# Two token halves, with each half's mixer woven slot by slot beside the other half's FFN stages

## The edit

The change is a rewrite of the whole kernel.

- The tokens are cut into two halves: half 0 has the first 1024 prompt tokens, half 1 the other 1024 and the 64 sample tokens. The FFN takes half 0 in tiles of 512, half 1 in tiles of 384, 384 and 320.
- Everything is feature-major, x and y too (the host reorders them and the weights). The FFN's output comes out feature-major, and a norm sums squares over features by a matmul with ones; there are no transposes of x.
- The FFN of one half (8 stages, `FST`) has one half's X on chip; between stages X goes to DRAM and comes back.
- On every engine two instruction streams are merged in a fixed order by `weave`: the slots of a mixer of one half and the units of FFN stages of the other half. Each has 4 of the 8 PSUM banks.
- A mixer is a pipeline of ticks: in tick T (10 slots in HGRN, 13 in GLA) the front part (projections, decay) belongs to block T, the scores and states to block T-1, the end to T-2.
- The state updates' results are kept in a row of buffers and converted by one ACT copy.
- All FFN weights are read once per half, so twice in all; mixer weights twice instead of five times.

The merging, the FFN on PE, the HGRN mixer on PE and ACT, and the order of the windows:

```diff
+HTOK = [1024, 1088]
+FT = [[(0, 512), (512, 512)], [(0, 384), (384, 384), (768, 320)]]
+BLK = [[(0, 512), (512, 512)], [(0, 512), (512, 512), (1024, 64)]]
...
+FST = [(0, 0, 0, 1, "in", "xd"), (1, 0, 0, 1, "in", "xd"), (0, 1, 0, 3, "xd", ""), (0, 0, 1, 4, "", "xd"),
+       (1, 1, 0, 3, "xd", ""), (1, 0, 1, 4, "", "xd"), (0, 1, 1, 6, "xd", "y"), (1, 1, 1, 6, "xd", "y")]
...
+def weave(m, f, nm, nf):
+    done = 0
+    for k in range(nm):
+        next(m, None)
+        upto = (k + 1) * nf // nm
+        while done < upto:
+            next(f, None)
+            done += 1
+    for _ in m:
+        assert False, "more slots than counted"
+    for _ in f:
+        assert False, "more units than counted"
...
+        X = sb("X", [128, 8, 1088])
+        H = [sb("HA", [128, 8, 1024], BF16), sb("HB", [128, 8, 1088], BF16)]
+        aT = sb("aT", [128, 11, 1088], BF16)
...
+        def pe_ffn(e, fs):
+            hf = FST[fs][0]
+            for g in range(2):
+                for jl in range(11):
+                    i = fs * 22 + g * 11 + jl
+                    for t, (t0, n) in enumerate(FT[hf]):
+                        p = p_idx(fs, g, jl, t)
+                        if g == 0 and jl == 0:
+                            h_ready_f(e, fs, t)
+                        if t == 0:
+                            e.wait_ge(ld_wi[i % NWI], 16 * (i // NWI + 1))
+                        for k, done in ((0, ffG), (1, ffU)):
+                            G = g_in(fs, g, jl, t) + k
+                            if G >= 4:
+                                e.wait_ge(*FREE[G - 4])
+                            for c in range(8):
+                                m = e.matmul(PS[G % 4][:, 0:n], lhsT=Wi[i % NWI][:, k, c, :], rhs=H[hf][:, c, t0:t0 + n], start=(c == 0), stop=(c == 7))
+                            m.then_inc(done.at(p, "m"), 1)
+                        yield
+                for d in range(8):
+                    i = fs * 16 + g * 8 + d
+                    for t, (t0, n) in enumerate(FT[hf]):
+                        if t == 0:
+                            e.wait_ge(ld_wo[i % NWO], 16 * (i // NWO + 1))
+                        if d == 0:
+                            e.wait_ge(*ffM.v(p_idx(fs, g, 10, t), "m"))
+                        G = g_out(fs, g, d, t)
+                        e.wait_ge(*FREE[G - 4])
+                        for jl in range(11):
+                            m = e.matmul(PS[G % 4][:, 0:n], lhsT=Wu[i % NWO][:, jl, :], rhs=aT[:, jl, t0:t0 + n], start=(jl == 0), stop=(jl == 10))
+                        m.then_inc(ffO.at(o_idx(fs, g, d, t), "m"), 1)
+                        yield
+            for t, (t0, n) in enumerate(FT[hf]):
+                G = g_ss(fs, t)
+                e.wait_ge(*FREE[G - 4])
+                e.wait_ge(*sqA.v(O_SQ[fs] + 7 * nt_of(fs) + t, "m"))
+                for c in range(8):
+                    m = e.matmul(PS[G % 4][:, 0:n], lhsT=ones[:, :], rhs=H[hf][:, c, t0:t0 + n], start=(c == 0), stop=(c == 7))
+                m.then_inc(ssP.at(S_BASE[fs] + t, "m"), 1)
+                yield
...
+        def x_store(e, fs):
+            hf, _, _, _, _, dst = FST[fs]
+            for t, (t0, n) in enumerate(FT[hf]):
+                e.wait_ge(*fnD.v(S_BASE[fs] + t, "c7"))
+                e.dma_start(out=(yout if dst == "y" else xd)[hf][:, :, t0:t0 + n], in_=X[:, :, t0:t0 + n]).then_inc(st_x, 16)
+        NSX = [sum(nt_of(j) for j in range(fs + 1) if FST[j][5]) for fs in range(NFS)]
+        def sp_ffn(e, fs):
+            hf, _, _, _, src, _ = FST[fs]
+            if fs > 0 and FST[fs - 1][5]:
+                x_store(e, fs - 1)
+                e.wait_ge(st_x, 16 * NSX[fs - 1])
+            if fs > 0 and src:
+                if src == "xd":
+                    e.wait_ge(st_xs, 16 * sum(OU_NB[:{2: 1, 4: 2, 6: 3, 7: 4}[fs]]))
+                for t, (t0, n) in enumerate(FT[hf]):
+                    e.dma_start(out=X[:, :, t0:t0 + n], in_=(xin if src == "in" else xd)[hf][:, :, t0:t0 + n]).then_inc(ld_x[t], 16)
+            for _ in range(f_units(fs)):
+                yield
...
+        def pe_hg(e, hf):
+            h_ready_m(e, hf)
+            take_over(e, ("n0", "ou0")[hf])
+            for T in range(10):
+                it, ic, io, fr, co, fi = hg_tick(hf, T)
+                h, b = divmod(T, 2)
+                bc = (T - 1) % 2
+                t0 = b * 512
+                yield
+                if fr:
+                    if fi:
+                        e.wait_ge(*hcA.v(io, "g"))
+                    elif co:
+                        e.wait_ge(*hfA.v(it - 1, "q"))
+                    proj(e, ("f", hf, h), hf, t0, 512, PJ).then_inc(hfP.at(it, "f"), 1)
+                if fi:
+                    e.wait_ge(*hcA.v(io, "sq"))
+                    e.wait_ge(*hcD.v(io, "s7"))
+                    e.matmul(PC2, lhsT=ones[:, :], rhs=SQ, start=True, stop=True).then_inc(hcP.at(io, "sq"), 1)
+                yield
+                yield
+                iv = hf * 4 + (h // 2) * 2 + b
+                val = fr and h % 2 == 0
+                if val:
+                    e.wait_ge(*hfA.v(it, "th"))
+                    wv(e, ("v", hf, h // 2))
+                    vproj(e, hf, t0, PJ).then_inc(hvP.at(iv, "v0"), 1)
+                yield
+                if co:
+                    e.wait_ge(*hcD.v(ic, "ke"))
+                    if fi:
+                        e.wait_ge(*hcD.v(io, "s7"))
+                    for ti in range(4):
+                        m = e.transpose(out=PC1b[:, ti * 128:(ti + 1) * 128], in_=KE[:, ti * 128:(ti + 1) * 128], identity=ident[:, :])
+                    m.then_inc(hcP.at(ic, "kt"), 1)
+                    if fi:
+                        e.wait_ge(*hoD.v(io, "on"))
+                    for ti in range(4):
+                        c0 = ti * 128
+                        m = e.matmul(PC0[:, c0:c0 + 128], lhsT=KI[:, c0:c0 + 128], rhs=QD[:, c0:c0 + 128], start=(ti == 0), stop=True, skip_group_check=True)
+                    m.then_inc(hcP.at(ic, "sc"), 1)
+                yield
+                if val:
+                    e.wait_ge(*hvA.v(iv, "v0"))
+                    vproj(e, hf, t0 + 256, PJ).then_inc(hvP.at(iv, "v1"), 1)
+                yield
+                if co:
+                    e.wait_ge(*hcA.v(ic, "kt"))
+                    hv = ((T - 1) // 2 % 2) * 128
+                    if T <= 2:
+                        e.wait_ge(*hvA.v(hf * 4 + T - 1, "v1"))
+                    for cc in range(2):
+                        for ti in range(4):
+                            m = e.matmul((PC1, PC2)[cc][:, ti * 128:(ti + 1) * 128], lhsT=KEt[cc * 64:cc * 64 + 64, ti * 128:(ti + 1) * 128],
+                                         rhs=VT[cc * 64:cc * 64 + 64, bc, ti, hv:hv + 128], start=(ti == 0), stop=True, skip_group_check=True)
+                        m.then_inc(hcP.at(ic, "u%d" % cc), 1)
+                yield
+                if fr:
+                    if val:
+                        e.wait_ge(*hvA.v(iv, "v1"))
+                    else:
+                        e.wait_ge(*hfA.v(it, "th"))
+                    proj(e, ("q", hf, h), hf, t0, 512, PJ).then_inc(hfP.at(it, "q"), 1)
+                yield
+                yield
+                if co:
+                    e.wait_ge(*hcD.v(ic, "sm"))
+                    e.wait_ge(*hcA.v(ic, "hc"))
+                    for ti in range(4):
+                        c0 = ti * 128
+                        e.matmul(PC0[:, c0:c0 + 128], lhsT=VT[:, bc, ti, hv:hv + 128], rhs=STm[:, c0:c0 + 128], start=True, stop=False, skip_group_check=True)
+                        for cc in range(2):
+                            q0 = c0 + cc * 64
+                            m = e.matmul(PC0[:, q0:q0 + 64], lhsT=SBF[:, ti * 2 + cc, :], rhs=QD[:, q0:q0 + 64], start=False, stop=True, skip_group_check=True)
+                    m.then_inc(hcP.at(ic, "o"), 1)
+                    if fr:
+                        e.wait_ge(*hfA.v(it, "q"))
+                    else:
+                        e.wait_ge(*hcA.v(io, "g"))
+                    proj(e, ("g", hf, (T - 1) // 2), hf, bc * 512, 512, PJ).then_inc(hcP.at(ic, "g"), 1)
+                yield
...
+        def act_hg(e, hf):
+            take_over(e, ("n0", "ou0")[hf])
+            for T in range(10):
+                it, ic, io, fr, co, fi = hg_tick(hf, T)
+                h, b = divmod(T, 2)
+                hc = (T - 1) // 2
+                if fi:
+                    e.wait_ge(*hcP.v(io, "o"))
+                    e.activation(out=SQ, in_=PC0, func=AF.Square).then_inc(hcA.at(io, "sq"), 1)
+                    e.wait_ge(*hcP.v(io, "g"))
+                    if T >= 3:
+                        e.wait_ge(*hoD.v(io - 1, "oa"))
+                    e.activation(out=GT, in_=PJ, func=AF.Silu).then_inc(hcA.at(io, "g"), 1)
+                yield
+                yield
+                if fr:
+                    e.wait_ge(*hfP.v(it, "f"))
+                    if T > 0:
```

(186 more changed lines are left out.)

3201 lines of the change are left out of this document (1839 added, 1362 removed).

## The computation

```python
for layer in range(2):
    x = x + 0.5 * swiglu(rmsnorm(x), w_in1, w_out1)        # 1024 -> 2*2816 -> 1024
    h = rmsnorm(x)
    if layer == 0:
        proj = h @ ab_w_in                                 # 1024 -> 3592
        o_a = hgrn2(q, f, i, g)                            # 4 heads, state 128 x 128
        o_b = mamba2(z, conv4(xbc), dt)                    # 8 heads, state 64 x 128
        x = x + concat(o_a, o_b) @ ab_w_out                # 1024 -> 1024
    else:
        proj = h @ gla_w_in                                # 1024 -> 3088
        x = x + gla(q, k, v, g, gk) @ gla_w_out            # 4 heads, state 128 x 256
    x = x + 0.5 * swiglu(rmsnorm(x), w_in2, w_out2)
y = rmsnorm(x)

# gated linear attention, per head and chunk (hgrn2 and gla):
g = cumsum(log_f); q_d = q*exp(g); k_i = k*exp(-g); k_e = k*exp(g_last - g)
o = tril(q_d @ k_i.T) @ v + q_d @ S
S = exp(g_last) * S + k_e.T @ v
# out: rmsnorm per head, times silu(gate)
```

## Where the time went without the edit

| | before |
|---|---|
| time, median of 3 runs | 4973.38 us (4971.03 to 5070.47) |
| span of the profiled execution (slowest core) | 4971.6 us |
| spans of the 8 cores | 4948.8 to 4971.6 us |
| mean granted TensorE clock, by core | 0.763 to 0.770 |
| busy: PE / DVE / ACT / POOL | 64% / 31% / 25% / 9% |
| chain that ended last | PE 57%, DVE 16%, ACT 11%, issue 9%, DMA 5% |
| HBM read | 344.33 MB, 75 GB/s over the span |

### One profiled run, no edit

How to read it: one execution, slowest core, us unless ns; L and a number is a source line. 1 busy time by engine, 2 the same in 40 slices (tenths; PEclk the granted TensorE clock), 3 DMA queues, 4 the chain that set the end, 5 groups by cost and what they waited for, 6 DMA issues and landing times.

```text
span 4971.6 us, 52639 instructions; the slowest of 8 cores (4948.8 to 4971.6 us)
## 1 busy us (share of the span) xinstructions
PE 3171.1 (64%) x17524; PEld 1558.6 (31%) x17524; DVE 1538.3 (31%) x2971; ACT 1243.9 (25%) x2686; POOL 445.1 (9%) x539
## 2 busy tenths in 40 slices
PE   1999934344444443344999799994455454239997
PEld 0444422122122222222444344442222222124443
DVE  1222234424334334333222322223322323332224
ACT  2201143233232232223101220114332322241012
POOL 0001001010000110100101000101011110111000
PEclk9999956566566665555999899996666666559998
DMA  7325123043232342554323131404254342753221
GB/s 122 30 18 58 14 18 39 4 43 32 24 29 24 36 26 20 87 104 71 35 37 39 28 30 18 54 3 41 26 56 43 39 44 46 123 104 36 36 29 70
DMA packets 556148, 215.83 MB, mean 43 GB/s; under 512 B 484736, under 2 KB 527632, under 8 KB 555888
## 3 DMA queue, kind: packets, MB, share of 16 engines
q0 software_dynamic: 486784, 158.63, 30.9%
q1 hardware_dynamic: 62576, 53.24, 3.8%
q10 hardware_dynamic: 6528, 0.58, 0.2%
HBM read 344.33 MB, written 26.69 MB: 75 GB/s over the span
## 4 chain that ended last, share of the span: by engine, by line
PE 57%; DVE 16%; ACT 11%; issue 9%; DMA 5%; SPq 2%; DVEq 1%; ACTq 0%; POOL 0%; POOLq 0%
PE ps L467 13%; PE ps L446 13%; PE ps L453 13%; PE ps L475 6%; PE ps L571 3%; DVE aT L1205 2%; ACT Wo L892 2%; PE ps L525 1%; PE ps L627 1%; DVE aT L1285 1%; DMA Wr<-ab_w_in 1%; PE ps L518 1%; ACT hT L869 1%; ACT junk L858 1%; DVE hn L1159 1%
## 5 line engine op out<-in xcount | busy, mean ns | idle before, releaser
L446 PE MATMUL ps<-hT,Wr 128*128 128x512 bf16 (+1 forms) x3520 | 706.8, 344 | 0.0
L453 PE MATMUL ps<-hT,Wr 128*128 128x512 bf16 (+1 forms) x3520 | 703.2, 343 | 0.0
L467 PE MATMUL ps<-Wo,aT 128*128 128x512 bf16 x2992 | 648.0, 379 | 0.0
L1174 DVE TENSOR_TENSOR aT<-sg,ps 128x512 bf16<-128x512 f32 (+1 forms) x440 | 260.0, 594 | 992.7 <-PE ps L453 987.7
L878 ACT ACTIVATE sg<-ps 128x512 f32<-128x512 f32 (+1 forms) x440 | 229.9, 523 | 1339.2 <-PE ps L446 1339.2
L475 PE MATMUL ps<-hT,Wr 128*128 128x512 bf16 (+3 forms) x1480 | 377.9, 426 | 189.6 <-DVE Wo L1219 78.5
L446 PEld LDWEIGHTS ps<-hT,Wr 128*128 128x128 bf16 x3520 | 303.3, 98 | 338.1 <-issue 8.3
L453 PEld LDWEIGHTS ps<-hT,Wr 128*128 128x128 bf16 x3520 | 303.2, 98 | 335.5 <-issue 5.7
L467 PEld LDWEIGHTS ps<-Wo,aT 128*128 128x128 bf16 x2992 | 293.6, 99 | 350.8 <-issue 3.4
L1181 DVE SCALAR_TENSOR_TENSOR X<-ps,X 128x512 f32<-128x512 f32 (+1 forms) x272 | 187.9, 691 | 460.8 <-PE ps L467 460.8
L426 PE MATMUL ps<-ident_sb,hn 128*128 128x128 bf16 (+1 forms) x816 | 96.4, 294 | 314.0 <-DVE hn L1159 207.3
(11 more groups left out here) (269 smaller groups left out, 2986.6 us busy)
## 6 DMA issues: line engine op xcount, KB each, us to landing
Wr<-ffn_w_in POOLq DMA_DIRECT2D x176, 256.0 KB, 5.2
Wr<-ab_w_in POOLq DMA_DIRECT2D x140, 256.0 KB, 6.5
Wr<-gla_w_in POOLq DMA_DIRECT2D x120, 256.0 KB, 5.5
Wo<-ffn_w_out POOLq DMA_DIRECT2D x8, 2816.0 KB, 19.9
Wr<-ab_w_out POOLq DMA_DIRECT2D x40, 256.0 KB, 5.0
Wr<-gla_w_out POOLq DMA_DIRECT2D x40, 256.0 KB, 4.7
X<-xp SPq DMA_DIRECT2D x16, 512.0 KB, 15.2
aT<-gs SPq DMA_DIRECT2D x4, 2048.0 KB, 13.9
```

What stands on the lines that cost most here:

```text
L446: i = e.matmul(PS[bg][:, 0:n], lhsT=Wr[w % 8][:, c, :], rhs=hT[:, c, t0:t0 + n], start=(c == 0), stop=(c == 7))
L453: i = e.matmul(PS[bg + 1][:, 0:n], lhsT=Wr[(w + 1) % 8][:, c, :], rhs=hT[:, c, t0:t0 + n], start=(c == 0), stop=(c == 7))
L467: i = e.matmul(PS[bo][0:r, :], lhsT=aT[:, jl, tt * 128:tt * 128 + r], rhs=Wo[:, jl, dh * 512:(dh + 1) * 512], start=(jl == 0), stop=(jl == ...
L1174: e.tensor_tensor(out=aT[:, jl, t0:t0 + n], in0=sg[p % 2][:, 0:n], in1=PS[5 + (p % 2) * 2][:, 0:n], op=ALU.mult).then_inc(ff_m.at(p, "mul" ...
```

## Forecast, written ahead of the run

The prediction took the sum of PE's work as the bound: 2,590 us at full clock, plus estimated waits at edges, hand-overs, ticks, SSD steps and samples, plus 150 us for lower clock, about 3,290 us; predicted 3,300, range 3,000 to 3,700.

## On the chip

New time over old: 0.7017, so faster.

The changed kernel takes 3489.36 us (median of 4 runs, the fastest 3486.86); the one before takes 4971 us. In some executions one die or both show a lower granted clock and a longer time, so the ratio, and every time and difference from here on, goes by executions without that, and a difference by the fastest of each kernel. The ratio is 0.7017, 95% interval 0.7003 to 0.703. The prediction was 3,300 us with a range of 3,000 to 3,700.

A forecast was written before the change was run, and what follows sets the result against it.

The forecast's parts named there:

- that PE's work sets the end, and no longer the mixers' chains: Whole kernel: FFN matmuls fill the mixers' waits between engines, so the sum of PE's work sets the end.
- the sum: Whole kernel: PE's work at full clock plus estimated waits and a clock allowance, about 3,290 us as written.
- 2,590 us of PE work at full clock: All PE work: FFN matmuls about 1,880 us, PE's other 1,113 us shrinking to about 710 us.
- 150 us for a clock below full: Merged windows: a PE that still waits is granted less than full clock for parts of them, 150 us.
- 562 us of waits: Whole kernel: the estimated waits at start and end, hand-overs, mixer ticks, SSD steps and sample sequences, 562 us.
- 40 mixer ticks (HGRN, GLA): Mixer ticks: the chain through ACT and DVE outlasts the PE work woven in, 6 us each, 240 us.
- 16 SSD steps: SSD mixer: the chain through ACT and DVE outlasts the woven PE work, 7 us a step, 112 us.
- sample sequences: Sample tokens in the mixers: 80 us added as an estimate.
- hand-overs, output projections: Six hand-overs of a half between FFN and mixer, where the norm chain is bare: 75 us.
- start and end: Kernel's edges: 35 us until the first norm is done, 20 us of final norm and store.
- that the mixers' chains stay what they were: Mixers: chains taken at their earlier length, some 2,600 us, with the gain from FFN matmuls filling their waits.
- its way to the other side: Mixers: hops queue behind FFN work, chains of 2,600 us double at low clock, 5,700 us; slower by over 2%: 0.03.

## Review

### Why the prediction was right, and where it was wrong

**The main cause, stated outright.** The time fell from 4971 to 3487 us, by 1,484 us. With the merge of mixers and FFN alone undone the rewritten kernel takes 3918 us. So 1,053 us, 71%, come from the rewrite itself and 431 us, 29%, from the merge. Of the 1,053 us, 873 us lie in the mixers, which take 1,807 us alone where they took 2,680 us; 182 us lie in the FFN stages, norms and edges (2,109 against 2,291 us, some 150 us of it in the FFN's matmuls; the two parts are read from stretches with edges at 5 to 10 us). Two pieces of the mixers' 873 us were tested. With the old chunk-by-chunk state update, a chain over DVE, ACT and PE, put back in HGRN, one of the three mixers, the unmerged kernel takes 148 us more. Without the ticks (three blocks at different steps at once) it takes 111 us more, all of it in HGRN; with the merge that costs 170 us. If the two add up, which no run shows, they are some 260 of the 318 us that HGRN gained. The other 555 us of the 873, in SSD (mamba2), GLA and the sample tokens, are not taken apart by any run; that fewer and larger operations made them is what the counts suggest (in an HGRN block DVE had 125 instructions and has 81, ACT 131 and some 70) and is not shown. The traces do show the same change of the state update in GLA (over its 128 updates DVE waited 180 us for PE before, and 60 us in all in the unmerged new kernel), but it was not put back there.

The split is read at the changed kernel, and the merge was never run with the old mixers. What the runs do show is that longer mixers did not make it worth more: it gave 431 us with the new mixers, 387 us with the old state update in HGRN (4,065.7 to 3,678.4 us) and 372 us without the ticks (4,029.1 to 3,656.7 us).

**Right in one window of four: that PE's work sets the end, and no longer the mixers' chains.** PE's busy share rose from 64 to 81%, and in the window of two FFN stages beside one GLA mixer it reached 95% at a granted clock of 0.98. In the other three windows PE stands idle for 152, 231 and 150 us, and there the chains still count: each lengthening of a mixer's chain that was tried cost more with the merge than without it.

**Right, in size: the sum.** The forecast had 2,590 us of PE work at full clock, 150 us for a clock below full, and 562 us of waits; these terms add up to 3,302 us, not to the 3,290 us that it wrote. Measured: 2,810 us of PE work as granted (70 us above the first two terms; the FFN's matmuls take 2,038 us of it, where 1,880 us were forecast at full clock) and 678 us without PE. The stretches of the changed kernel, a stage each (columns: length; busy PE, PEld, DVE, ACT, POOL; clock, DMA share, GB/s): the start with the first FFN stage; then HGRN, SSD (mamba2) and output projection of half 0; HGRN, SSD, samples in HGRN, samples in SSD and output of half 1; GLA and output of half 0; GLA, samples and output of half 1; the last FFN stage.

```profile
0.00:333.00 333.00, 245.31 (x1113) 109.87 (x1114) 87.40 (x140) 72.48 (x124) 28.30 (x57) 0.98 0.54 102
...
333.00:585.00 252.00, 213.07 (x1421) 126.20 (x1420) 100.72 (x198) 107.93 (x170) 18.99 (x36) 0.94 0.44 81
585.00:860.00 275.00, 198.33 (x1211) 122.47 (x1209) 128.19 (x238) 114.19 (x224) 33.96 (x46) 0.86 0.31 49
860.00:955.00 95.00, 58.16 (x278) 28.29 (x278) 40.57 (x70) 20.36 (x39) 6.34 (x12) 0.82 0.54 111
955.00:1270.00 315.00, 272.41 (x1462) 129.95 (x1463) 112.33 (x201) 117.08 (x180) 24.48 (x46) 0.93 0.45 89
1270.00:1570.00 300.00, 226.50 (x1200) 117.52 (x1198) 147.14 (x252) 121.72 (x224) 37.86 (x53) 0.90 0.36 57
1570.00:1680.00 110.00, 62.14 (x336) 26.63 (x333) 39.41 (x47) 19.00 (x24) 10.58 (x20) 0.72 0.58 136
1680.00:1815.00 135.00, 101.19 (x611) 46.76 (x610) 48.46 (x78) 35.02 (x64) 12.16 (x23) 0.82 0.57 125
1815.00:1935.00 120.00, 86.72 (x430) 38.28 (x429) 48.38 (x87) 28.70 (x54) 8.97 (x17) 0.87 0.56 135
1935.00:2485.00 550.00, 538.45 (x3624) 333.39 (x3623) 196.53 (x361) 175.96 (x302) 44.86 (x85) 0.99 0.45 84
2485.00:2610.00 125.00, 103.84 (x610) 59.55 (x608) 49.83 (x88) 32.71 (x62) 10.55 (x20) 0.92 0.50 102
2610.00:2975.00 365.00, 307.90 (x1740) 151.71 (x1740) 124.30 (x205) 133.66 (x200) 29.87 (x57) 0.93 0.45 88
2975.00:3110.00 135.00, 70.47 (x392) 29.70 (x392) 59.17 (x58) 23.04 (x22) 7.64 (x15) 0.68 0.56 152
3110.00:3215.00 105.00, 76.99 (x378) 33.69 (x378) 40.87 (x69) 24.29 (x46) 4.75 (x9) 0.88 0.41 102
3215.00:3488.50 273.50, 248.48 (x1608) 157.51 (x1608) 81.15 (x156) 50.38 (x102) 16.36 (x31) 0.96 0.52 109
```

Length less PE's busy time gives PE's idle time by kind of stage:

| PE idle, us | forecast | measured |
|---|---|---|
| 40 mixer ticks (HGRN, GLA) | 240 | 150 |
| 16 SSD steps | 112 | 150 |
| sample sequences | 80 | 146 |
| hand-overs, output projections | 75 | 119 |
| start and end | 55 | 113 |
| sum | 562 | 678 |

The mis-sized terms are the sample sequences, the edges, the hand-overs and the SSD steps, 206 us too small together, and the ticks, 90 us too large; that these cancel in part is luck. At the start, 35 us were forecast until the first norm is done, and PE began its FFN at 79 us: the table of columns that ACT and DVE need first was the sixth load issued on its queue. Its issue began at 28.6 us, as the issue of the third load alone had taken 19 us, and it landed at 59 us.

**Wrong: that the mixers' chains stay what they were.** The prediction put the whole gain on FFN matmuls that fill the mixers' waits, and its way to the other side started from chains of 2,600 us that might double. They take 1,807 us alone. The sum came out near because it was built from PE's work and from estimated waits, not from the chains' old length; that these waits would be so short with the old chains is not shown, and with the old state update in HGRN alone the merged kernel takes 3,678 us.

**Half right: that hops behind FFN operations lengthen a chain (the forecast's way to a slower kernel, in which they double).** With the merge, HGRN takes 252 and 315 us where it takes about 200 alone, and the window as a whole is still shorter, 622 us against 750 us with the FFN stage and the mixer one after the other. But a merged chain costs more than a bare one: the old state update in HGRN costs 148 us unmerged and 191 us merged.

The Trainium skill, "Perfetto Trace Analysis", section "Optimization Strategy", says that where a kernel has several regimes, performance may be improved by interleaving them, in addition to optimizing within each. Both parts are seen here, 431 us from interleaving and 1,053 us from the rest of the rewrite.

### What to carry to other kernels

Before two kinds of work are merged, time the new form of each alone, by the same program with the merge undone: here that one run moved 71% of the gain to another cause. A merge of in-order engine streams pays by its grain; with ten mixer slots in a row about 300 of its 431 us were lost. Here it did not hide a chain that hops over three engines (148 us unmerged, 191 us merged), so shorten the chain first: form all inputs of a recurrence, run its steps in a row on one engine, and convert the results in one operation.

### What the runs showed of the hardware

- PE's granted clock beside PE's busy share, a stretch each: in a HGRN block of the kernel before 0.63 at 44%; unmerged 0.77 at 53% in HGRN and 0.85 at 62% in GLA; merged 0.94 at 85% in HGRN. The busy share alone does not fix it: the sample tokens of GLA beside an FFN stage had 0.68 at 52%. The sample tokens without FFN, 31 to 36% busy, had 0.53 to 0.59. No run takes apart what sets it.
- With all eight cores in FFN stretches the granted clock was 1.00 on each of them for 450 us in a row and a 512-column matmul took 0.216 us (666 of them in 144.1 us), the 2.4 GHz level; this was in the kernel before. The Trainium skill, "TensorE: Matmul & The Clock Gate", section "Seeing it yourself", has the clock of a die at 13/16 when three or more of its cores run dense matmuls; the rows read here do not agree, and the measurement decides.
- What was read from HBM rose from 344.33 to 453.82 MB, in 70% of the time. The FFN weights, loaded once per half, are 69 MB of the rise (176 loads of 512 KB and 128 of 352 KB, where it was 176 of 256 KB and 8 of 2816 KB); the rest is what X's ways through DRAM add and fewer mixer loads save, which is not split up here. No FFN stretch waited for a weight: L453 and L466 were idle 17 us over the whole kernel, nearly all of it for DVE's norm.
